# A ring of 15 units behind the first stage, and the key and value projection in plain float32

### What is the reference?

```python
# layer 0
h = h + diff_attention(rms_norm(h, a_norm), a_w_qkv, ..., a_w_o, rel_bias)
h = h + peer(rms_norm(h, ffn_norm[0]), peer_w_query[0], peer_sub_keys[0], peer_u[0], peer_v[0])
k_sh, v_sh = split(rms_norm(h, kv_norm) @ kv_w)          # 4 heads of 64 each; k is RMS-normed per head
# layer 1
h = h + sliding_window_attention(rms_norm(h, b_norm), k_sh, v_sh, b_w_q, ..., b_w_o, rel_bias)
h = h + peer(rms_norm(h, ffn_norm[1]), peer_w_query[1], peer_sub_keys[1], peer_u[1], peer_v[1])

def peer(x, w_query, sub_keys, u, v):      # per token: 8 heads pick 16 of 16384 experts each
    experts, g = product_key_top16(x @ w_query, sub_keys)
    a = gelu(einsum('thkd,td->thk', u[experts], x))
    return einsum('thk,thkd->td', g * a, v[experts])
```

### Which lines change?

- Behind the first stage, that is from the first expert row of layer 0 on, the ring has WIDE = 15 places. The first 8 expert units take the places that they had; the next 7 take new ones, and wait until the query projection has read its last piece; from then on each unit waits for the one 15 back. The new places lie over buffers that are no longer used: three over `whi` and `wlo`, four over `hT`.
- The kv projection is plain float32. PE turns h itself, and DVE multiplies the gain in as it copies out of PSUM (`kv_operand_dve`, into `kvT`); the picked own tokens likewise (`bq_operand_dve`). The gains kv_norm and b_norm come as columns, two loads of 8 KB at the start in place of two of 1 MB.
- With that the split of kv's weights and tokens goes, ACT's part in bq's operand too, and the mean and inverse for kv stand behind the operands on DVE.

```diff
-RING = 8
+RING, WIDE = 8, 15
-PLAIN = {"qkv": (), "o0": (0, 1), "pq0": (0, 1), "kv": ()}
+PLAIN = {"qkv": (), "o0": (0, 1), "pq0": (0, 1), "kv": (0, 1, 2, 3)}
...
+FIRST_WIDE = RING_AT["u0", 0]
+PLACE, PREVIOUS, LANDING, _seen, _last = [], [], [], {}, {}
 for _unit, (_name, _) in enumerate(RING_ORDER):
-    _at = _unit % RING, by_queue(_name)
+    _place = _unit % RING
+    if _unit >= FIRST_WIDE:
+        _place = (_unit - FIRST_WIDE) % WIDE
+        if _place < RING:
+            _place = (FIRST_WIDE + _place) % RING
+    _at = _place, by_queue(_name)
...
+        with ExitStack() as c:
+            whi = sb("whi", [P, SPLITS, PIECE], F32R, c)
+            wlo = sb("wlo", [P, SPLITS, PIECE], F32R, c)
+        wide_w = sb("wide_w", [P, SPLITS, UNIT])
...
+        with ExitStack() as c:
+            hT = sb("hT", [P, KC, 2, 2 * P], F32R, c)
+        wide_h = sb("wide_h", [P, WIDE - RING - SPLITS, UNIT])
...
         def wait_free(eng, unit):
-            if unit >= RING:
-                eng.wait_ge(*freed(unit - RING))
+            if PREVIOUS[unit] is not None:
+                eng.wait_ge(*freed(PREVIOUS[unit]))
+            elif PLACE[unit] >= RING:
+                eng.wait_ge(consumed, PIECE0["kv"])
...
+        def kv_turn_pe(pe, c):
+            pe.wait_ge(h_ready, c + 1)
             if c == 0:
+                pe.wait_ge(sc_copied, 4)
             for x in range(4):
                 k = 4 * c + x
+                last = nc.tensor.transpose(ps[:, 4 + c, x * P:(x + 1) * P], h[:, k * P:(k + 1) * P], ident[:, :])
+            last.then_inc(kv_turned, 1)
+            for x in range(4):
+                k = 4 * c + x
+                last = nc.tensor.matmul(ps[:, c, x * OWN:(x + 1) * OWN], h[:, k * P:(k + 1) * P], pick[:, 0:OWN],
                                         start=True, stop=True)
             last.then_inc(bq_turned, 1)
...
+        def kv_operand_dve(v, c):
+            v.wait_ge(kv_turned, c + 1)
+            four = slice(4 * c, 4 * c + 4)
+            nc.vector.tensor_tensor(kvT[:, four, :], ps[:, 4 + c, :].rearrange("p (k t) -> p k t", t=P),
+                                    gkv[:, four].unsqueeze(2).to_broadcast([P, 4, P]), ALU.mult).then_inc(kv_op, 1)
...
         def own_pe(pe):
-            pe.wait_ge(h_ready, QUARTERS)
+            pe.wait_ge(bq_op, QUARTERS)
...
-            g.wait_ge(xg_ready, QUARTERS * S_KV)
-            g.dma_start(g_row[:, :], d["g_kv"].to_broadcast([P, D])).then_inc(g_in, 16)
-            g.dma_start(g_own[:, :], d["g_b"].to_broadcast([P, D])).then_inc(g_own_in, 16)
+            g.wait_ge(xg_ready, QUARTERS * (S_PQ0 + 1))
...
-            start_lo(v, "kv")
-            v.wait_ge(g_in, 48)
-            for c in range(QUARTERS + 2):
+            for c in range(QUARTERS + 1):
                 if c < QUARTERS:
                     experts_end(v, c)
-                if 1 <= c <= QUARTERS:
-                    v.wait_ge(h_ready, c)
-                    gain_dve(c - 1, h, xg, g_row)
-                if c >= 2:
-                    turn_lo(v, S_KV, WINDOW_TILE, c - 2)
-            project_dve(v, "kv", kv_beside)
+                if c >= 1:
+                    kv_operand_dve(v, c - 1)
+                    bq_operand_dve(v, c - 1)
+            mean_dve(v, link, N_KV)
+            inverse_dve(v, N_KV).then_inc(inverse_ready, 1)
```

More of the change, by code:

```diff
@@ L372, in landing, with place @@
         def landing(unit):
-            return landed[by_queue(RING_ORDER[unit][0])][unit % RING]
+            return landed[by_queue(RING_ORDER[unit][0])][PLACE[unit]]
+        def place(unit):
+            n = PLACE[unit]
+            if n < RING:
+                return raw[:, n, :]
+            return wide_w[:, n - RING, :] if n < RING + SPLITS else wide_h[:, n - RING - SPLITS, :]
         def bias(q):
@@ L388, in piece_raw @@
             unit = RING_AT[name, n // 2]
-            return raw[:, unit % RING, n % 2 * PIECE:(n % 2 + 1) * PIECE]
+            return place(unit)[:, n % 2 * PIECE:(n % 2 + 1) * PIECE]
         def split_hi(a, name, n):
@@ L415, in started @@
         def started(name, n):
-            return name in ("qkv", "kv") and n < SPLITS
+            return name == "qkv" and n < SPLITS
         def project_act(a, name, beside):
@@ L507, in lo_at @@
         def lo_at(s, c):
-            split = [(s2, c2) for s2 in range(S_KV + 1) for c2 in range(QUARTERS)
+            split = [(s2, c2) for s2 in range(S_PQ0 + 1) for c2 in range(QUARTERS)
                      if not (s2 == S_O0 and c2 in PLAIN["o0"]) and not (s2 == S_PQ0 and c2 in PLAIN["pq0"])]
@@ L905, in own_unit_pe @@
             wait_landed(pe, unit)
-            rows = raw[:, unit % RING, :].rearrange("p (k g n) -> p k g n", k=blocks, n=n)
+            rows = place(unit).rearrange("p (k g n) -> p k g n", k=blocks, n=n)
             for x in range(blocks):
@@ L1129, in experts_pool @@
                 wait_free(g, unit)
-                g.indirect_dma_start(raw[:, unit % RING, :], None, d[kind + str(layer)],
+                g.indirect_dma_start(place(unit), None, d[kind + str(layer)],
                                      bass.IndirectOffsetOnAxis(ap=peers[layer]["idx"][:, k:k + 1], axis=0)).then_inc(landing(unit), 16)
@@ L1144, in experts_dve @@
                 wait_landed(v, unit)
-                rows = raw[:, unit % RING, :]
+                rows = place(unit)
                 nc.vector.tensor_tensor_reduce(out=rows, in0=rows, in1=xg[:, :], scale=1.0, scalar=0.0, op0=ALU.mult,
@@ L1197, in experts_pe @@
                     to, width = (ps[:, q, :], P) if layer == 0 else (ps[quadrant(q), V1_BANK, :], OWN)
-                    last = nc.tensor.matmul(to, peers[layer]["diag"][:, k % G, 0:width], raw[:, unit % RING, q * NB:(q + 1) * NB],
+                    last = nc.tensor.matmul(to, peers[layer]["diag"][:, k % G, 0:width], place(unit)[:, q * NB:(q + 1) * NB],
                                             start=(k == 0), stop=(k == n - 1))
@@ L1213, in build @@
         N_WINDOW, N_FAR, N_PQ0, N_KV, N_PQ1, N_OWN = range(6)
-        S_WINDOW, S_FAR, S_O0, S_PQ0, S_KV = range(5)
+        S_WINDOW, S_FAR, S_O0, S_PQ0 = range(4)
         inverse = lambda r: rstd[:, r:r + 1]
@@ L1232, in _ @@
                     wait_free(sp, unit)
-                    sp.dma_start(raw[:, unit % RING, :], d[name][i]).then_inc(landing(unit), 16)
+                    sp.dma_start(place(unit), d[name][i]).then_inc(landing(unit), 16)
             sp.wait_ge(h_ready, QUARTERS + 1)
@@ L1244, in _ @@
             g.dma_start(sink[:, :, :].rearrange("p k m -> p (k m)"), d["sinks"]).then_inc(consts, 16)
-            for to, name in ((buckets, "buckets"), (rel, "rel"), (gcol, "gcol"), (iota, "iota"), (pick, "pick"),
+            for to, name in ((buckets, "buckets"), (rel, "rel"), (gcol, "gcol"), (gkv, "gkv"), (gb, "gb"), (iota, "iota"), (pick, "pick"),
                              (pmask, "mask")):
@@ L1642, in kv_free @@
             def kv_free(g):
-                pass
+                pe.wait_ge(bq_op, 1)
             def kv_operand(g, c):
-                pe.wait_ge(ht_lo, lo_at(S_KV, c))
+                pe.wait_ge(kv_op, c + 1)
             def query_end():
```

73 lines of the change are left out of this document (25 added, 48 removed).

### What does the profiler show before the change?

The page is one execution under the profiler, slowest core; times in us unless marked ns, Lnnn a source line. Parts: engine busy times, 40 slices in busy tenths (PEclk is TensorE's granted clock), DMA queues, the critical chain, the costliest instruction groups (busy, mean ns, idle before and its releaser), DMA issues.

```text
span 1590.8 us, 10205 instructions; the slowest of 8 cores (1569.2 to 1590.8 us)
## 1 busy us (share of the span) xinstructions
PE 1115.4 (70%) x3574; PEld 554.5 (35%) x3574; DVE 738.4 (46%) x1194; ACT 344.3 (22%) x661; POOL 451.7 (28%) x382
## 2 busy tenths in 40 slices
PE   5989999999866666766667667776667766623233
PEld 4777788666422222222222222222222411200000
DVE  5757676455865444445443333433332410273332
ACT  4646567353310101011010000000001320010000
POOL 1041120000244444333444444443441000153231
PEclk9989989998988999898898898888998956655555
DMA  9985664488889999999999999999999799999998
GB/s 300 277 249 193 204 216 179 164 277 290 295 290 341 339 334 340 336 337 340 338 337 340 335 342 332 345 339 338 330 324 346 240 337 346 328 337 341 337 342 298
DMA packets 69073, 487.27 MB, mean 306 GB/s; under 512 B 8288, under 2 KB 8432, under 8 KB 10528
## 3 DMA queue, kind: packets, MB, share of 16 engines
q0 software_dynamic: 48960, 345.79, 64.7%
q1 hardware_dynamic: 20064, 140.85, 26.2%
HBM read 485.56 MB, written 1.05 MB: 306 GB/s over the span
## 4 chain that ended last, share of the span: by engine, by line
DMA 57%; PE 29%; issue 7%; DVE 4%; POOL 2%; ACT 1%; POOLq 0%; DVEq 0%; ACTq 0%
DMA raw<-in_v,idx 34%; DMA raw<-in_u,idx 14%; PE ps L1198 9%; PE ps L466 4%; PE ps L468 4%; PE ps L467 4%; PE ps L454 3%; DMA raw<-in_o 3%; DMA raw<-in_pq 1%; DMA raw<-in_bq 1%; DVE raw L1146 1%; POOL raw L1130 1%; DMA bias_sb<-bias_rows 1%; PE ps L909 1%; DMA bias_rows<-brow_sb 1%
## 5 line engine op out<-in xcount | busy, mean ns | idle before, releaser
L1198 PE MATMUL ps<-raw,diag 128*128 128x512 f32 (+1 forms) x1280 | 611.1, 759 | 383.0 <-DMA raw<-in_v,idx 297.5
L1146 DVE CUSTOM_DVE_ANT_0 raw<-raw,xg 128x2048 f32<-128x2048 f32 x160 | 366.6, 2291 | 528.0 <-DMA raw<-in_u,idx 528.0
L1198 PEld LDWEIGHTS ps<-raw,diag 128*128 128x128 f32 (+1 forms) x1280 | 221.6, 203 | 770.5 <-issue 628.7
L1130 POOL DMA_INDIRECT raw<-in_v,idx x160 | 247.5, 1547 | 459.9 <-PE ps L1198 430.8
L1130 POOL DMA_INDIRECT raw<-in_u,idx x160 | 154.9, 968 | 328.6 <-DVE idx L1100 217.0
L404 DVE TENSOR_TENSOR wlo<-raw,whi 128x1024 fp32r<-128x1024 f32 x136 | 172.3, 1271 | 111.7 <-ACT whi L397 110.9
L466 PE MATMUL ps<-whi,hT 128*128 128x512 f32 x400 | 175.8, 439 | 14.7 <-DVE wlo L404 12.7
L397 ACT ACTIVATE whi<-raw 128x1024 fp32r<-128x1024 f32 x136 | 141.9, 1055 | 111.1 <-PE ps L468 105.5
L467 PE MATMUL ps<-wlo,hT 128*128 128x512 f32 x400 | 163.9, 410 | 0.0
L468 PE MATMUL ps<-whi,hT 128*128 128x512 f32 x400 | 163.8, 409 | 0.0
L1179 ACT ACTIVATE ga<-ua,rstd 128x4 f32<-128x4 f32 x40 | 11.9, 297 | 621.7 <-DVE ua L1146 621.7
(11 more groups left out here) (216 smaller groups left out, 648.4 us busy)
## 6 DMA issues: line engine op xcount, KB each, us to landing
raw<-in_qkv SPq DMA_DIRECT2D x48, 1024.0 KB, 12.4
raw<-in_o SPq DMA_DIRECT2D x32, 1024.0 KB, 8.3
raw<-in_pq SPq DMA_DIRECT2D x32, 1024.0 KB, 18.2
raw<-in_bq SPq DMA_DIRECT2D x16, 1024.0 KB, 10.1
bias_sb<-bias_rows POOLq DMA_DIRECT2D x32, 128.0 KB, 10.3
raw<-in_kv SPq DMA_DIRECT2D x4, 1024.0 KB, 11.4
raw<-in_u,idx POOLq DMA_INDIRECT x160, 21.3
raw<-in_v,idx POOLq DMA_INDIRECT x160, 20.6
```

The source lines that it names most:

```text
L1130: g.indirect_dma_start(raw[:, unit % RING, :], None, d[kind + str(layer)], bass.IndirectOffsetOnAxis(ap=peers[layer]["idx"][:, k:k + 1], a ...
L1146: nc.vector.tensor_tensor_reduce(out=rows, in0=rows, in1=xg[:, :], scale=1.0, scalar=0.0, op0=ALU.mult, op1=ALU.add, accum_out=b["ua"][:, ...
L1198: last = nc.tensor.matmul(to, peers[layer]["diag"][:, k % G, 0:width], raw[:, unit % RING, q * NB:(q + 1) * NB], start=(k == 0), stop=(k = ...
```

### What were the times without the change?

| what | us |
|---|---|
| median of 3 timed runs | 1601.43 (1598.08 to 1603.91) |
| profiled execution, device time | 1593.75 |
| its span, slowest core (core 0) | 1590.8 |
| spans of the 8 cores | 1569.2 to 1590.8 |
| PE busy | 1115.4 (70%) |
| DVE busy | 738.4 (46%) |
| ACT busy | 344.3 (22%) |
| POOL busy | 451.7 (28%) |
| DMA moved | 487.27 MB, mean 306 GB/s |

### Did it help?

The kernel needs nearly the same time, 0.44% less.

The changed kernel has its median at 1592.28 us over 20 runs, the kernel before at 1599.87 us over 20: ratio 0.9956, 95% interval 0.9940 to 0.9973. That is 7 us less, clear of no change, inside the range, and about half of the 13 us forecast. Some executions of either kernel lie between 1622 and 1636 us; the ratios here leave them out. The profiled execution took 1597.53 us, with a span of 1595.5 us on core 0. It is one execution, 5 us above the median, and its total says nothing of the change; what it is good for is where the stream of units runs and where not.

The account below looks back on a forecast made before the run. The prediction took the stream of 1 MB units at 338 GB/s as the bound. Gains of 4.7 + 7.6 + 0.5 = 12.8, say 13 us, took the median from 1601.43 to 1588 us, range 1579 to 1602.

Parts of the forecast that it names:

- What bounds the kernel: From the first expert rows on, a stream of 1 MB units at 338 GB/s, 3.1 us each; engine steps count only by DMA idle.
- The start of the expert rows: At 430 to 460 us seven more places bring the stream to about 338 GB/s: gain 4.7 us, between 3.75 and 5.7.
- Kv and bq fetched further ahead: Between first experts and kv projection, eleven units fetched early instead of four leave 2.8 us idle: gain 7.6 us, bounds 4.4 and 10.9.
- never 5 us below 200 GB/s behind the last v row: Sign that the gap between the first experts and the kv projection mostly closes.
- The plain projection: Kv projection on PE: 16 plain products in 6.9 us instead of 16.5, 9.6 us less, but by itself worth 0.
- Gains as columns: Two 1 MB broadcast loads go, two of 8 KB come at the start: gain 0, at most 1 us cost.
- The late last row: Last v row of the first expert stage lands 28 us later, projection starts near 1257 us, costing nothing while the stream has work.
- rival D: Slower because the chain from the late last v row to the second stage's index becomes the bound; 1619 us at 145 us; chance 0.06.
- A landing of 40 us or more for v127: Sign for the late last row: the last v row lands 40 us or more after issue, against 34.30 before.
- Ring of 15 later on: At 1385 to 1400 us, where the second stage's first rows wait for their index: gain 0.5 us, of 0 to 0.9.
- rival E: With 15 units in flight row fetches run slower, 1% being 11 us from 460 to 1585 us; 1610 at 2%; chance 0.06.
- case A: The forecast itself: the stream is the bound and both gaps mostly close, 1584 to 1594 us; chance 0.60.

Follow-up runs that it names:

- b4: Changed kernel, but SP's kv and bq units also wait for the unit 10 back while that is an expert row: 0.9884 of the kernel before.
- c3: Changed kernel with SP's kv and bq held at 10 back, and pq1's first-half turn and scores one unit earlier on PE: 0.9884 of the kernel before.
- c4: Changed kernel, but SP's kv and bq units held at 12 back while that is an expert row: 0.9891 of the kernel before.
- a1: The changed kernel run again without a further edit, on the first group's chip: 1589.76 us, 0.9936 of the kernel before.
- b2: Changed kernel, but from the 33rd expert unit of layer 0 SP and POOL also wait for the unit 8 back: 0.9969 of the kernel before.
- a2: Changed kernel with the ring held at 8 places, keeping plain kv projection and gains as columns: 0.9987 of the kernel before.
- b3: Changed kernel, but expert units 8 to 31 of layer 0 also wait for the unit 8 back, 15 places later: 0.9979 of the kernel before.
- c1: Changed kernel with each of the 16 plain kv products formed twice, second result unused: 1.0022 of the kernel before.
- a3: Changed kernel, but SP's kv and bq units also wait for the unit 8 back while that is an expert row: 1585.49 us, 0.9924 of the kernel before.
- a4: Changed kernel, but from the 33rd expert unit of layer 0 POOL also waits for the unit 8 back, SP as changed: 0.9957 of the kernel before.

### Why was the prediction right or wrong, point by point?

**What bounds the kernel: right.** The time follows the stream at both ends. The three that keep it at 333 to 338 GB/s in 1200 to 1300 us (b4, c3, c4) are the three near 0.989, and the one at 265 is the slowest. In between the order isn't kept: a1 at 303 has 0.9936 and b2 at 313 has 0.9969, on two chips and with intervals that overlap.

**The start of the expert rows, 4.7 us (3.75 to 5.7): too high, and outside its bounds.** The mean of the cores reached 333 GB/s, of the 330 or more foretold (core 0 alone 326), and no wait of POOL for PE of 6 us is left. By the stream it gave (333 - 297)*30/338 = 3.2 us, and b2 against a2 says 3, below the 3.75. I had set core 0 between its own loss and its neighbour's; the mean of all cores was the better measure. (The Trainium skill, HBM Reference, section Specifications (TRN2), where the prediction says Access: the two cores of one memory domain share its bandwidth. By that the pair's 3.75 us was the figure, and the runs lie nearer to it than to core 0's 5.7.)

**Kv and bq fetched further ahead, 7.6 us (4.4 to 10.9): this is the step that failed.** The stream gave (305 - 300)*100/338 = 1.5 us, and not even that by the places, as a2 has with 8 the 303 GB/s that a1 has with 15, and b2 313 to b3's 310; b3 against a2 says 1.3 us by the times. Each is below my lower bound. The sign that I had set, never 5 us below 200 GB/s behind the last v row, did not hold: 192 and 23 GB/s on core 0. The step reads "when the last row has landed, SP has about two units in flight ... Fetching resumes at 9.0 us: idle 2.8 us". Its 9.0 us was near: kv 0 was read at 1264.54 + 3.44 = 1268.0 us, 9.4 us after the last expert product, but by luck: the first product of kv came 5.9 us after the last expert product and not 7.3, and the four products of kv 0 took 3.44 us and not 1.7. And it counted the units in flight from the landing of the last row and the 9.0 us from the end of its product. Between the two PE reads the row, 5.1 us (1253.49 to 1258.61), and SP may issue nothing. So the stretch to cover is 5.1 + 9.4 = 14.5 us, from the row's landing to the reading of kv 0. To cover it there are one unit in flight at its start (issued by 1250.9 us) and the one issued at 1258.64 us, 3.1 us each: 14.5 - 6.2 = 8.3 us idle, where core 0 measured 9.8 and the forecast left 2.8. That is an estimate from the order of the issues; no version was run with the 5.1 us alone taken away.

**The plain projection: mis-sized by two.** The row "3.44 PE ps L454 x8" is four products, not eight: a plain float32 product leaves two records, as the 28 and 4 records of kv's 16 products show. One takes 0.86 us, the 16 take 14.1 us and not 6.9, and PE saves 2.4 us of 16.5, not 9.6. That its length is covered by the stream failed too: c1 shows 14 more us coming back as 10 to 14. The prediction had this as its other case ("13.8 with each at twice that", "if the stream did not cover it") and took neither into the sum. "By itself 0" would have asked for free places, and there was one.

**Gains as columns, 0: in keeping with** a2, where all that stands beside the ring gives 0.9987 with an interval across 1.

**The late last row: right in size, wrong in that it costs nothing.** Foretold at 1257 us, measured end of product 1258.61 on core 0, 24 us later than before; on the mean of the cores it is 17 us (1242 and 1225). PE did wait for o1 units again (1.05 and 2.27 us before two of them at 1321 to 1325 us), and the chain to the index never became the bound, so rival D is out. But what delayed the row is the same thing as what emptied the queue behind it. I had both halves, the sharing of the queues as a delay and the free places as a cover, and didn't see that units fetched early are units not left to fetch in the gap. b4, c3 and c4 hold them back and by their ratios lie 7 to 11 us below the changed kernel, about the size of the prediction's term; a3 lies 2 to 5 us below it. (The Trainium skill, DMA: Bandwidth & Descriptors, section Queues, rings and completion order: an engine goes round robin between queues with work. The v rows 6.1 and 6.6 us apart, twice the 3.1 us of a unit, agree, and this was the rule that spoke against the change: it held where the forecast had set it aside.)

**A landing of 40 us or more for v127: no sign of anything.** With 15 in flight every v row of mid stage takes that, 42.61 us in the row of the chain. The first row of the second stage came 4 us earlier (mean of cores 1369 and 1373), not 10.

**Ring of 15 later on, 0.5 us: nothing seen of it.** In 1350 to 1400 us b3, with 15 places, moves 330 GB/s on the mean of the cores and b2, with 8, moves 332; half a microsecond is under what the times can show.

**The rate (rival E): wrong, shown.** Same rate with 8 and with 15 in flight on the same chip.

**The sum.** 13 us forecast, 7 measured at first and 10 in a1. By the times the terms came to 3 us for the start (b2 against a2), 1.3 for the second gap and all behind it (b3 against a2) and 2 for what stands beside the ring (a2), each within its noise: 6.3 us together. Of the forecast's 12.8 the second gap lacks 7.6 - 1.3 = 6.3 us, the start 1.7 and the later ring 0.5; the 2 us beside the ring, priced at 0, came in addition and may as well be nothing. That the total came nearer than its largest term is luck in this part. 1592.28 us lies within the 1584 to 1594 of case A, near its slower end, though what case A says of the gaps, that both mostly close, holds for one of them alone.

### What carries over to other kernels?

When a ring of transfers is the bound, ask at each phase change how many places are free and how many units are in flight at the moment when the last unit of the old phase has been read, and compare their time with the time until the first unit of the new phase has been read. A deeper ring makes this no better if the next phase's transfers may fill it early: hold them back, so that the urgent ones get the whole bandwidth and the cover is still to be fetched. Here four free places in place of one, by one more wait, were worth about as much as the whole change again, by ratios from different chips (0.989 against 0.9936 to 0.9956).

Before pricing from a row, divide by the work that it stands for, not by its count of records. And compare rates between kernels on one chip only.

### What did the runs show of the hardware that I had not expected?

Three chips gave the same kernel before medians of 1600.07, 1584.91 and 1583.00 us, 1% apart; the rate of the row fetches with all cores at work was 335.1 to 335.9 GB/s a core on the first and 338.4 to 339.5 on the other two, whatever version ran. That is more than most of the effects studied here.

The v rows with 15 in flight land some 43 us after their issue and with 8 some 20 us (a1 and a4), at the same rate: in this full stream the added depth brought latency and nothing else.
